# Differential attention inside a decoder layer: 24 of 48 projection copies per sequence move from ScalarE to VectorE

**Profiler page.** One profiled execution on the slowest core, in us unless ns is written; L12 is line 12 of the kernel. 1 busy time (PEld: TensorE's weight loads), 2 busy tenths in 40 slices (PEclk: granted clock), 3 DMA queues, 4 the chain that ended last, 5 costly groups with the idle time before them and its releaser, 6 DMA issues.

```text
span 2460.4 us, 46880 instructions; the slowest of 8 cores (2445.1 to 2460.4 us)
## 1 busy us (share of the span) xinstructions
PE 2294.1 (93%) x15648; PEld 1161.9 (47%) x15648; DVE 1197.1 (49%) x2580; ACT 1127.8 (46%) x1481; POOL 757.1 (31%) x1437
## 2 busy tenths in 40 slices
PE   6998989999999999999997988999999999999997
PEld 3544545555444444444445444555544444444443
DVE  3557453555697122212872664535566952222247
ACT  4377889887134110111434777988752331101112
POOL 2044443433036100010841544443321441001027
PEclk9999999999999999999999999999999999999999
DMA  9711222511535720152985103151142445203302
GB/s 234 126 18 18 37 57 41 84 23 25 123 39 124 141 40 13 18 82 36 262 164 99 19 14 72 30 90 32 23 103 51 88 97 95 40 1 60 57 19 119
DMA packets 159912, 172.92 MB, mean 70 GB/s; under 512 B 103360, under 2 KB 108736, under 8 KB 159168
## 3 DMA queue, kind: packets, MB, share of 16 engines
q0 software_dynamic: 50176, 72.17, 19.5%
q1 hardware_dynamic: 109504, 97.75, 16.1%
HBM read 187.50 MB, written 16.78 MB: 83 GB/s over the span
## 4 chain that ended last, share of the span: by engine, by line
PE 70%; DVE 9%; ACT 7%; issue 5%; DMA 4%; SPq 3%; POOL 1%; DVEq 0%; ACTq 0%; POOLq 0%
PE ps L1839 12%; PE ps L1814 12%; PE ps L1819 12%; PE ps L607 7%; ACT PT L1114 5%; PE ps L1019 4%; PE ps L1375 4%; PE ps L1390 4%; PE ps L1720 2%; PE ps L1357 2%; PE ps L1081 2%; PE ps L1042 2%; PE ps L1073 2%; PE ps L1578 2%; PE ps L1586 2%
## 5 line engine op out<-in xcount | busy, mean ns | idle before, releaser
L1114 ACT ACTIVATE PT<-ps 128x1024 bf16<-128x1024 f32 (+2 forms) x496 | 438.7, 936 | 71.2 <-PE ps L1019 66.4
L1850 ACT ACTIVATE sgt<-ps 128x512 bf16<-128x512 f32 x176 | 105.1, 597 | 650.4 <-PE ps L1814 650.3
L1814 PE MATMUL ps<-h1T,wgub 128*128 128x512 bf16 x1408 | 335.5, 381 | 11.1 <-DMA h1T<-hbf 9.4
L1871 DVE TENSOR_TENSOR AT<-ps,sgt 128x512 bf16<-128x512 f32 x176 | 121.6, 691 | 454.8 <-PE ps L1819 451.0
L1819 PE MATMUL ps<-h1T,wgub 128*128 128x512 bf16 x1408 | 333.0, 379 | 0.0
L1839 PE MATMUL ps<-WDN,AT 128*128 128x512 bf16 x1408 | 304.5, 379 | 0.0
L1422 ACT ACTIVATE DT<-ps 128x1024 bf16<-128x1024 f32 (+1 forms) x288 | 267.1, 977 | 70.6 <-PE ps L1357 70.6
L1142 POOL TENSOR_SCALAR_AFFINE_SELECT PT<-PT 128x128 bf16<-128x128 bf16 x512 | 153.7, 323 | 275.1 <-ACT PT L1114 272.1
L1814 PEld LDWEIGHTS ps<-h1T,wgub 128*128 128x128 bf16 x1408 | 137.9, 98 | 180.3 <-issue 16.7
L1819 PEld LDWEIGHTS ps<-h1T,wgub 128*128 128x128 bf16 x1408 | 137.9, 98 | 167.1 <-issue 2.2
L1839 PEld LDWEIGHTS ps<-WDN,AT 128*128 128x128 bf16 x1408 | 137.8, 98 | 166.1
(11 more groups left out here) (173 smaller groups left out, 3030.7 us busy)
## 6 DMA issues: line engine op xcount, KB each, us to landing
wgub<-wgu POOLq DMA_DIRECT2D x44, 512.0 KB, 6.4
z2acc<-x SPq DMA_DIRECT2D x32, 512.0 KB, 8.7
out<-z2acc SPq DMA_DIRECT2D x32, 512.0 KB, 2.8
mwbuf<-wgm POOLq DMA_DIRECT2D x48, 256.0 KB, 4.8
WDN<-wdn POOLq DMA_DIRECT2D x44, 256.0 KB, 13.0
xs<-x SPq DMA_DIRECT2D x16, 512.0 KB, 20.4
xf<-x SPq DMA_DIRECT2D x16, 512.0 KB, 6.6
wbuf<-wn POOLq DMA_DIRECT2D x16, 256.0 KB, 9.9
```

The source lines that it names most:

```text
L1114: act.activation(out=PT[n % NPT][:, 0:w], in_=ps[:, b:b + 2, :].rearrange("p b q -> p (b q)")[:, 0:w], func=AF.Exp, scale=0.125).then_inc( ...
L1814: mm = pe.matmul(pb(b), lhsT=wgub[j % 3][:, k, 0:128], rhs=h1T[:, k, cs], start=k == 0, stop=k == 7)
```

**Timings so far.**

| what | value |
|---|---|
| time, median of 3 runs | 2595.75 us |
| lowest and highest of the three | 2463.27 and 2653.89 us |
| the profiled execution's own time | 2462.32 us |
| its span, slowest core (core 7) | 2460.4 us |
| spans of the eight cores | 2445.1 to 2460.4 us |
| PE busy | 2294.1 us (93%) |
| DVE busy | 1197.1 us (49%) |
| ACT busy | 1127.8 us (46%) |
| POOL busy | 757.1 us (31%) |

**Computes.**

```python
def hybrid_mixer(x, w_in, ...):                # x (16, 2048, 1024)
    proj = x @ w_in
    (q_nsa, k_c, v_c, k_s, v_s, k_w, v_w, g_nsa, q_df, k_df, v_df, g_merge) = jnp.split(proj, split_at, axis=-1)
    ...                                         # q_nsa 8 heads of 64; k, v in 2 groups
    o_cmp, probs = compressed_attention(q_nsa, k_cmp, v_cmp)
    idx = select_blocks(probs, S)
    o_slc = selected_attention(q_rot, rope_partial(k_s, pos), v_s, idx)
    o_win = window_attention(q_rot, rope_partial(k_w, pos), v_w)
    y_a = gates[..., 0:1] * o_cmp + gates[..., 1:2] * o_slc + gates[..., 2:3] * o_win
    q_df = rope_partial(q_df.reshape(B, S, 4, 2, 64), pos)     # 512 channels; rotary on 16 of each 64
    k_df = rope_partial(k_df.reshape(B, S, 4, 2, 64), pos)     # 512 channels
    v_df = v_df.reshape(B, S, 4, 128)                          # 512 channels
    y_b = diff_attention(q_df, k_df, v_df, ...)
    merged = gm[:, :, 0] * (y_a @ w_branch_a) + gm[:, :, 1] * (y_b @ w_branch_b)
    return merged @ w_o

h = layer_norm(ALPHA * x + hybrid_mixer(x, ...))
h = layer_norm(ALPHA * h + swiglu(h, w_gate_up, w_down))       # hidden 2816
```

**Modification.**

`act_na` no longer copies a tile of units 2 to 7 out of bank 7; `dve_na` does, through the new `dp_keep`, at the place in its list where it also takes up the tiles to rotate: ahead of the closings of step n for the tile that TensorE completes at step n + 3. TensorE's wait ahead of the next tile, the DMAs' wait and the wait ahead of the differential attention name VectorE's signal for these tiles.

```diff
--- before.py
+++ after.py
@@ -1065,7 +1065,7 @@
 
             m, k0, k1 = st["fill"]
             if k0 == 0 and m in fill_ahead:
-                pe.wait_ge(*at("dun_a", (s, fill_ahead[m])))
+                pe.wait_ge(*at(*emptied(s, fill_ahead[m])))
             if m < NTT:
                 if m == 0:
                     pe.wait_ge(*at("wdv", s))
@@ -1107,7 +1107,8 @@
         for n, st in enumerate(steps):
             b, w = 2 * (n % 2), st["width"]
             if st["fill"] and st["fill"][2] == 8:
-                dp_copy(s, st["fill"][0])
+                if st["fill"][0] < NTT + 8:
+                    dp_copy(s, st["fill"][0])
             act.wait_ge(*at("nqk", (s, n)))
             if n >= NPT:
                 act.wait_ge(*at("npv", (s, n - NPT)))
@@ -1243,6 +1244,8 @@
             done = steps[n + 3]["fill"] if n + 3 < len(steps) else None
             if done and done[2] == 8 and NTT <= done[0] < NTT + 8:
                 turn_rotary(done[0])
+            elif done and done[2] == 8 and done[0] >= NTT + 8:
+                dp_keep(s, done[0])
             if st["selT"] is not None:
                 masks(st["selT"])
             for kind, g, Q, hh, kb, c0, c1, off, mask, opens, closes in st["segs"]:
@@ -1280,7 +1283,7 @@
         def put_back(u):
 
             to, which, part = (QD, KD)[u % 2], u % 2, u // 2
-            sp.wait_ge(*at("dun_v" if u < 2 else "dun_a", (s, NTT + 4 * u + 3)))
+            sp.wait_ge(*at("dun_v", (s, NTT + 4 * u + 3)))
             for j in range(4):
                 for c in range(2):
                     if part == 0:
@@ -1334,13 +1337,21 @@
             if m > NTT:
                 act.wait_ge(*at("drot", (s, "dp", m - 1)))
             act.copy(out=draw[:], in_=pb(7)).then_inc(*tick("dun_a", (s, m)))
-        else:
-            if tg == 0 and u >= 4:
-                act.wait_ge(*at(f"dput{u % 2}", (s, u - 2)))
-            elif tg == 0:
-                act.wait_ge(*at("rope0", s))
-                act.wait_ge(*at("rope1", s))
-            act.copy(out=stage[2 + u % 2][:, tg * 512:(tg + 1) * 512], in_=pb(7)).then_inc(*tick("dun_a", (s, m)))
+
+    def dp_keep(s, m):
+
+        u, tg = DP_TILES[m - NTT]
+        dve.wait_ge(*at("dproj", (s, m)))
+        if tg == 0 and u >= 4:
+            dve.wait_ge(*at(f"dput{u % 2}", (s, u - 2)))
+        elif tg == 0:
+            dve.wait_ge(*at("rope0", s))
+            dve.wait_ge(*at("rope1", s))
+        dve.tensor_copy(out=stage[2 + u % 2][:, tg * 512:(tg + 1) * 512], in_=pb(7)).then_inc(*tick("dun_v", (s, m)))
+
+    def emptied(s, m):
+
+        return "dun_v" if m >= NTT + 8 else "dun_a", (s, m)
 
     def pe_da(s):
         steps = diff_steps(s)
@@ -1393,7 +1404,7 @@
                 mm.then_inc(*tick("gate", (s, u)))
 
         pe.wait_ge(*at("nexp", (s, last_exp(s))))
-        pe.wait_ge(*at("dun_a", (s, 47)))
+        pe.wait_ge(*at("dun_v", (s, 47)))
         pe.wait_ge(*at("droped", (s, 1, 3, 1, 1)))
         for which in range(2):
             pe.wait_ge(*at(f"dput{which}", (s, 6 + which)))
```

**Outcome.** The edit cost 0.87% of the run time.

The changed kernel is slower: its time is 1.0087 times that of the kernel before, with a 95% interval of 1.0067 to 1.0108, about 21 us of 2464. It took 2482.2 to 2485.1 us, and the profiled execution 2482.71 us against 2462.32 us.

The account below looks back on a forecast made before the run. The prediction had TensorE and ScalarE trading the lead in the sparse attentions, with VectorE having room. From 2463 us it took 5 us for ScalarE's relief and added 3 us for the late bank: 2461 us, range 2449 to 2475 us.

Parts of the forecast that it names:

- VectorE has room: In the two sparse attentions, 301 us each, VectorE is busy only 159.3 us, against TensorE's 265.5 and ScalarE's 241.3 us.
- 3 us for the late bank: Bank 7 is freed later, as VectorE copies only after closings queued ahead and TensorE's next projection tile waits: 3 us lost.
- The prediction's other worry: A copy queued behind VectorE's 6.6 us wait for a DMA holds TensorE; included in the 3 us put on late freeing.
- 5 us from the relief of ScalarE: Taking 28.1 us of copies off ScalarE shortens TensorE's waits for the exponential, ceiling 14.4 us; a third expected, 5 us.
- VectorE's own load: VectorE's copies in both sparse attentions, 0.65 us each, about 31 us, were to fall in time it mostly spends idle.
- The way to a slower kernel that the prediction named: VectorE's closings and DMA waits hold the only projection bank; 48 copies cost TensorE 0.5 us more each, 24 us: 2485 us.

**Why the prediction was wrong.**

The prediction was 2461 us and no change that counts, in a range of 2449 to 2475 us. The changed kernel took 1.0087 times the time of before (1.0067 to 1.0108), 2482 to 2485 us.

**The main cause.** All projection tiles pass through one bank of PSUM, the memory that TensorE writes its results to, and TensorE starts the next tile only when the last one is copied out. VectorE runs in order, and the copy stands in its list behind the closings of the heads (the scaling and adding up of each head's finished sum), so that the bank is held until they are done and then for the 0.69 us of the copy. TensorE waited 34.4 us for this, in 28 places of up to 3.2 us, where it had waited 0.4 us before. With ScalarE still copying every tile, and TensorE made to wait as well for an equally long multiplication at VectorE's places, the kernel took 1.0103 times the time of before: the whole loss, without the change's relief or its reads of the bank. With VectorE copying only the ten tiles of a sequence (of 24) where no such wait had been, the waits fell to 0.2 us and the ratio to 1.0016; with it copying only the other fourteen, the waits were 34.6 us and the ratio 1.0118. The Trainium skill says of the queues of ScalarE and VectorE that they are "strict FIFO" (page "PSUM — Partial Sum Buffer", section "Engine vs sequencer instructions"); by that rule, the trace agrees: the late copy has no idle time before it.

**"VectorE has room" was the failing step.** The prediction concluded it from the busy time: VectorE was busy for 159.3 us of 301 us of a sparse attention. That is an average. The copy stands in VectorE's list behind the closings of the step before, and those can start only when TensorE has done that step's values, which it does just before it completes the tile. So wherever a head closes in the step or two before, VectorE is busy exactly when the copy is due. At the worst place it was choosing blocks and closing a branch for over 3 us. This could have been read from the kernel: the copy of the tile that TensorE completes at the start of its iteration n stands behind closings that wait for the last values of iteration n - 1.

**"3 us for the late bank" was the mis-sized term.** The prediction did name the closings queued ahead of the copy, but it put 3 us on them without working it out. The waits measured 34.4 us. Less than that reached the end: the sparse attentions grew by 22.7 us. TensorE's waits for ScalarE's exponential (14.2 to 8.5 us) and for the closings (36.7 to 32.7 us of idle time before the values' matmuls, 6.6 us to none before the transposes of the selection mask) shrank, since TensorE arrived later at them. Over all matmul groups of the stage, on the slowest core of each kernel, TensorE's idle time rose from 72.9 to 89.8 us, 16.9 us, and the same matmuls took 5.7 us longer, together 22.6 us. (The granted clock in 119 to 420 us was 0.95 instead of 0.97; in 1329 to 1630 us it was 0.96 in both.) The prediction's other worry, a copy queued behind VectorE's wait for a DMA, came to nothing: VectorE waited 5.6 us for that DMA in the first sequence, and the next copy behind it held TensorE for 0.2 us.

**"5 us from the relief of ScalarE" was right by itself.** The prediction took a third of the time that TensorE waits for ScalarE's exponentials. With nobody copying, so with 28 us off ScalarE and nothing in exchange, the time was 0.9989 of before (0.9977 to 1.0001), the two sparse attentions together took 4.3 us less, and the wait for the exponential fell from 14.2 to 10.0 us on the same core. But in the changed kernel this relief was covered by the new waits. With TensorE waiting as long for a multiplication on VectorE and ScalarE still copying, the wait for the exponential fell from 14.6 to 9.7 us through TensorE's lateness alone (8.5 us on the same core in the changed kernel), and the two stages took 622.3 us, against 621.5 us with the relief.

**VectorE's own load was left out of the sum.** The prediction put it into idle time, at no price. A multiplication about as long as the copy, for which nobody waits, at each of the 48 places, cost 5.6 us (1.0023), and the waits for the closings behind it grew by 3.2 us; it also made GpSimd's masks some 12 ns longer each, so the price of the copy's own load may be a little less.

**The way to a slower kernel that the prediction named was the one that happened.** It gave each of the 48 copies 0.5 us more of wait and 2485 us. The waits came to 34.4 us over 48 copies, 0.72 us each, and the time to 2482 to 2485 us. The closeness of the times is partly luck: 34.4 us of waits became about 21 us of time. The way was named, but kept outside the range.

**What to carry to other kernels.**

Before an operation that frees the only buffer of a busy engine is moved to another engine, look at what stands ahead of it in that engine's list at that moment, and not at the engine's busy share. The engine with less to do is the wrong one if it has long bursts in its list; what counts is the longest burst between "ready" and "freed", plus the operation itself. And it pays to take the load off an engine once with nothing in exchange before moving it: here that was worth about 3 us in the time, not separable from nothing, and 4.3 us in the stage, so no placement of the copies could have gained much. The Trainium skill advises to let matmul groups go through several PSUM banks in turn (page "Perfetto Trace Analysis", section "Matmuls"); here every bank was in use and only one was left for the projections, and the trace shows late copies as waits of TensorE, 34.4 us in 28 places. A second bank was not tried.

**What the runs showed that was not expected.**

With ScalarE still copying and TensorE made to wait also for a 59 ns instruction at the copies' places in VectorE's list, TensorE waited 21.6 us in 18 places and the kernel took 10 us more: the wait is for the engine's turn, and the length of the instruction adds to it. The price of waits and load was not additive: 8.2 us for that turn alone and 4.3 us for the 0.7 us multiplications alone, with nobody waiting, made 23.5 us together in the two sparse attentions. And about half of the new waits was no loss: of the 34.4 us in the changed kernel, TensorE got back 17.5 us in shorter waits elsewhere, and its idle time in the stage grew by 16.9 us.
